# A new order of the query blocks in two attention stages of a hybrid decoder layer

## What was changed

The blocks of the fox and dsa units come in the order 7, 0, 6, 1, 5, 2, 4, 3 instead of 7, 6, 5, 4, 3, 2, 1, 0. The heads of a block stay together, and the sliding-window units keep their order. The numbers that count groups, which were worked out from the block, are now counted from the list of units; their values per position are as before.

```diff
--- before.py
+++ after.py
@@ -67,7 +67,7 @@
 
 
 U_FOX, U_SWA, U_DSA = 0, HEADS * TT, HEADS * TT + TT
-O_FOX, O_SWA, O_DSA = 0, 2 * TT, 3 * TT
+O_SWA, O_DSA = 2 * TT, 3 * TT
 
 
 MIX0 = 1
@@ -308,19 +308,23 @@
 
 
 
-        fox_units = [("fox", b, 2 * pair + j) for pair in range(2) for b in reversed(range(TT)) for j in range(2)]
+        mixed = [b for i in range(TT // 2) for b in (TT - 1 - i, i)]
+        fox_units = [("fox", b, 2 * pair + j) for pair in range(2) for b in mixed for j in range(2)]
         swa_units = [("swa", b, None) for b in range(TT)]
-        dsa_units = [("dsa", b, h) for b in reversed(range(TT)) for h in range(HEADS)]
+        dsa_units = [("dsa", b, h) for b in mixed for h in range(HEADS)]
         units = fox_units + swa_units + dsa_units
 
+        ends = [kind == "swa" or h in ((1, 3) if kind == "fox" else (HEADS - 1,)) for kind, b, h in units]
+
+        def groups_split(u):
+            return sum(end and kind != "swa" for end, (kind, b, h) in zip(ends[:u + 1], units))
+
         def group_of(u):
 
             kind, b, h = units[u]
-            if kind == "fox":
-                return O_FOX + h // 2 * TT + TT - 1 - b, h % 2 == 0, h % 2 == 1
-            if kind == "swa":
-                return O_SWA + b, True, True
-            return O_DSA + TT - 1 - b, h == 0, h == HEADS - 1
+            n = {"fox": 2, "swa": 1, "dsa": HEADS}[kind]
+            j = (h or 0) % n
+            return ends[:u].count(True), j == 0, j == n - 1
 
         def group_bank(u):
             return ps[:, 2 + group_of(u)[0] % 2, :]
@@ -1446,7 +1450,7 @@
                     dst, src = group_turned(u, y_s)
                     dve.tensor_copy(dst, src).then_inc(s_of, 1)
                 else:
-                    dve.wait_ge(s_o_hi, (g if kind == "fox" else g - TT) + 1)
+                    dve.wait_ge(s_o_hi, groups_split(u))
                     dst, src = group_turned(u, y_lo(1))
                     hi, _ = group_turned(u, y_hi(1))
                     dve.tensor_tensor(dst, src, hi.bitcast(F32), ALU.subtract).then_inc(s_of, 1)
```

## The program it belongs to

```python
def _fox(q, k, v, f_logit):            # 4 heads of 64
    F = jnp.cumsum(jax.nn.log_sigmoid(f_logit), axis=1)
    ...
    def blk(args):
        logits = einsum('bqhd,bkhd->bhqk', qb, k) * scale + Fq[..., None] - Ft[:, :, None, :]
        logits = jnp.where(causal, logits, -jnp.inf)
        p = jax.nn.softmax(logits, axis=-1)
        return jnp.einsum('bhqk,bkhd->bqhd', p, v)

def _dsa(q, k, v, qi, ki, wi, slopes):  # 4 heads, one shared key and value
    def blk(args):
        ...
        _, idx = lax.top_k(score, topk)         # 256 keys of each query
        logits = q . k[idx] * scale - slope * dist
        p = softmax(logits)
        return einsum('bhqk,bqkd->bqhd', p, v[idx])
```

## The kernel as it stood

| | |
|---|---|
| median of 3 runs | 1837.4 us (1834.18 to 1841.05) |
| the profiled execution's own time | 1835.78 us |
| span of the profiled execution | 1834.0 us |
| TensorE matmul busy | 1742.1 us (95%) |
| VectorE busy | 888.7 us (48%) |
| ScalarE busy | 592.0 us (32%) |
| TensorE's part of the chain that ended last | 89% |

### One profiled run, no edit

The page is one execution under the profiler, slowest core; times in us unless marked ns, Lnnn a source line. Parts: engine busy times, 40 slices in busy tenths (PEclk is TensorE's granted clock), DMA queues, the critical chain, the costliest instruction groups (busy, mean ns, idle before and its releaser), DMA issues.

```text
span 1834.0 us, 22463 instructions
## 1 busy us (share of the span) xinstructions
PE 1742.1 (95%) x8340; PEld 1454.7 (79%) x8340; DVE 888.7 (48%) x1576; ACT 592.0 (32%) x965; POOL 647.1 (35%) x363
## 2 busy tenths in 40 slices
PE   2999999999999999899999979999999999999996
PEld 2887878877888888797887768888888888888885
DVE  5615646469999999275754252221122122022116
ACT  2434234472232222364334473212122112211213
POOL 0521221004356565401884444224214322321424
PEclk9999999998999999999999989999999999999998
DMA  8121131011111111503764212112102111111202
GB/s 302 57 82 45 59 96 39 9 50 32 54 43 54 46 43 63 166 1 137 284 203 161 81 35 69 35 46 65 49 23 69 57 34 46 57 34 46 69 23 92
DMA packets 36292, 135.58 MB, mean 74 GB/s; under 512 B 4496, under 2 KB 4496, under 8 KB 36240
## 3 DMA queue, kind: packets, MB, share of 16 engines
q1 hardware_dynamic: 34000, 127.55, 20.6%
q0 software_dynamic: 2240, 7.34, 1.9%
HBM read 118.62 MB, written 9.96 MB: 70 GB/s over the span
## 4 chain that ended last, share of the span: by engine, by line
PE 89%; DVE 5%; ACT 3%; DMA 2%; issue 1%; POOL 1%; SPq 0%; DVEq 0%; ACTq 0%
PE ps L484 26%; PE ps L486 26%; PE ps L485 26%; PE ps L673 4%; PE ps L652 2%; PE ps L578 1%; PE ps L579 1%; DMA region_b<-in_w_ada 1%; DVE region_a L1569 1%; DVE h_t L1535 1%; ACT y_t L873 1%; ACT region_d L1030 0%; PE ps L684 0%; PE ps L504 0%; DVE region_a L1583 0%
## 5 line engine op out<-in xcount | busy, mean ns | idle before, releaser
L484 PE MATMUL ps<-h_t,w_t 128*128 128x512 f32 x1632 | 640.6, 392 | 6.1 <-POOL w_t L1107 2.4
L485 PE MATMUL ps<-h_t,w_t 128*128 128x512 f32 x1632 | 637.6, 391 | 0.0
L486 PE MATMUL ps<-h_t,w_t 128*128 128x512 f32 x1632 | 637.3, 391 | 0.0
L484 PEld LDWEIGHTS ps<-h_t,w_t 128*128 128x128 f32 x1632 | 308.0, 189 | 73.6 <-issue 4.0
L486 PEld LDWEIGHTS ps<-h_t,w_t 128*128 128x128 f32 x1632 | 307.8, 189 | 64.5
L485 PEld LDWEIGHTS ps<-h_t,w_t 128*128 128x128 f32 x1632 | 308.1, 189 | 64.1 <-issue 0.5
L1107 POOL TENSOR_TENSOR w_t<-raw,w_t 128x1280 fp32r<-128x1280 f32 (+1 forms) x67 | 183.2, 2734 | 251.3 <-ACT w_t L833 161.1
L1578 DVE TENSOR_TENSOR region_d<-ps,region_d 128x512 f32<-128x512 f32 x44 | 30.4, 692 | 439.8 <-PE ps L486 439.8
L1583 DVE TENSOR_TENSOR region_a<-ps,region_a 128x512 f32<-128x512 f32 x176 | 121.1, 691 | 109.5 <-PE ps L486 109.5
L1344 DVE MAX8 top<-region_b 128x8 f32<-128x384 f32 (+5 forms) x192 | 157.9, 882 | 17.3 <-issue 16.7
L1347 DVE MATCH_REPLACE8 region_b<-top,region_b 128x384 f32<-128x384 f32 (+5 forms) x192 | 166.1, 876 | 0.0
(11 more groups left out here) (184 smaller groups left out, 2182.2 us busy)
## 6 DMA issues: line engine op xcount, KB each, us to landing
raw<-in_w_ffn SPq DMA_DIRECT2D x66, 512.0 KB, 3.5
region_b<-in_w_ada SPq DMA_DIRECT2D x48, 512.0 KB, 4.4
raw<-in_w_gates SPq DMA_DIRECT2D x32, 640.0 KB, 3.9
raw<-in_w_z SPq DMA_DIRECT2D x18, 512.0 KB, 3.3
raw<-in_w_o SPq DMA_DIRECT2D x16, 512.0 KB, 3.6
region_a<-in_x SPq DMA_DIRECT2D x8, 512.0 KB, 11.7
mix_dram<-region_a SPq DMA_DIRECT2D x8, 512.0 KB, 6.0
region_a<-mix_dram SPq DMA_DIRECT2D x8, 512.0 KB, 6.6
```

The source lines that it names most:

```text
L484: pe.matmul(o, a_hi, m_hi, start=first, stop=False)
L485: pe.matmul(o, a_hi, m_lo, start=False, stop=False)
L486: return pe.matmul(o, a_lo, m_hi, start=False, stop=last)
```

## Expected

The prediction took TensorE to bound the kernel where the change acts. Border stalls of 6.3 us less 7.8 us won at stage ends gave -1.5 us, no change that matters: 1836 us, range 1828 to 1842 us.

## Measured

Slower: a run takes 0.85% more time than it did.

The new order is slower: 1852.54 us median (1852.02 to 1853.33) beside 1836.22 us for the order before, a ratio of 1.0085 with a 95% interval of 1.0072 to 1.0097. That is 16 us more, outside the forecast range of 1828 to 1842 us.

The account below looks back on a forecast made before the run.

Parts of the forecast that it names:

- 7.8 us won at the stage ends: Ends of the attention stages: 4.3 us of 7.3 us TensorE idle time won, plus 3.5 us of the clock's 5.1 us.
- 6.3 us lost at borders: Small-to-large block borders, three per head sweep: stalls of 0.8 us at six and 0.5 us at three.
- Its first step: Attention stages: TensorE is busy all the time in the middle; only five stretches at the ends leave it idle, 7.3 us.
- three windows at the stage ends: Stage ends with granted clock at 0.83, 0.94 and 0.72, together costing about 5.1 us; about 3.5 us taken as won.
- The prediction's slower case: All nine borders stall for the whole 2.3 us chain, same gain: about 1850 us; chance of slower 0.12.
- 0.8 us at each of six borders: Forgetting heads: estimated stall where a large unit's maximum waits for the small unit two places ahead to be turned.
- 4.3 us of idle time: Five stretches at stage ends: the part of 7.3 us TensorE idle time taken as won, about 3 us staying.
- The gain at the sliding window: Stage end with clock 0.83, costing about 1.7 us; part of the 5.1 us of which about 3.5 us is won.
- 0.5 us each: Sparse attention: estimated stall at each of three small-to-large borders, where two more logits lie between.
- The gain at the last end: End of the sparse attention, clock 0.72, costing about 2.8 us; part of the 5.1 us of which about 3.5 us is won.

## Review

### Why the prediction was wrong

The prediction was "no change that matters", 1836 us, as the sum of 7.8 us won at the stage ends and 6.3 us lost at borders. The kernel took 16 us more than before.

**The main cause is TensorE's clock at the start of the two stages of the forgetting heads, and the prediction had no term for it.** Its first step, that only the ends of the stages have gaps, was already wrong of the trace before. At the start of the first stage TensorE waited there for VectorE's maximum and ScalarE's exponential, 1.00 and 1.75 us, and the prediction counted that stage from about 269 us, behind both:

```profile
265.48 0.50 PE L578 MATMUL ps<-y_t,stack_a 128*128 128x512 f32 x1 [1.00 <-DVE mx L1479]
...
268.37 1.78 PE L652 MATMUL ps<-const,region_a 128*128 128x128 f32 x8 [1.75 <-ACT region_a L955]
```

The new order makes such gaps longer. After the first two units, block 7, the new order has units of block 0. TensorE issues logits two units ahead, so while the first unit goes through VectorE and ScalarE it had the logits of block 6 to do, and now has those of block 0, 0.5 us in place of 1.1 to 1.2 us. Its waits ahead of the first two turnings of the second stage grew from 0.30 and 0.41 us to 0.95 and 1.05 us, and in the first stage the wait ahead of the first turning from 1.75 to 2.38 us. Then the granted clock fell to 0.50 (1.2 GHz) and TensorE, busy almost without a break, worked at half speed from about 356 to 370 us; in the first stage from about 271 to 285 us. In the order before the second stage had no drop at its start and the first one of about 3 us. With 16 otherwise useless matmuls in those gaps and the new order unchanged, the clock stayed at 1.00, the two stages got 5.71 and 5.54 us shorter and the kernel went from 1852.54 to 1843.94 us. With two large blocks ahead of the first small one (7, 6, 0, 5, 1, 4, 2, 3) the clock held as well, and the kernel took 1840.26 us. In two executions in which the clock happened not to fall in the second stage, with the same order of its units and the same gaps, it took 78.35 and 78.42 us in place of 84.11 us. The Trainium skill, on the page "TensorE: Matmul & The Clock Gate" (Part 1, what is actually happening), says that the lower clock is the default and that activity releases the throttle; the trace agrees in that the clock was 0.81 and 0.51 in the two windows at and behind the gaps (350 to 370 us) and 1.00 in the same windows once the gaps were filled. It does not agree in that TensorE was busy for the whole of the second window, and the clock stayed at 0.51.

The prediction did read the clock, in three windows at the stage ends. It asked how much of those dips would go, and not where the new order would make a fresh one. The trace before had a warning: even with block 6 behind it, the first stage began with a clock of 0.51 from 270 to 272 us. The prediction's slower case, about 1850 us, lies near the measured time, but by another way, a full stall at every one of nine borders.

**In the forgetting heads borders and ends are measured only together, and come near what was forecast.** The prediction took 0.8 us at each of six borders, 4.8 us. Of the 4.3 us of idle time that it took as won, these ends would have about 2.2 us, an estimate by their part of the idle time (3.8 of 7.3 us); that leaves 2.6 us lost. With the order 7, 6, 0, 5, 1, 4, 2, 3, which has as many borders, the two stages together took 120.2 us, and 120.5 us in the trace of the order before. But that trace has two short dips of the clock, at the start of the first stage and at the sliding window. In another execution of the order before (only the sparse attention's bias pass, which comes later, was left out) the clock stayed at 1.00 at both places, and the two stages took 118.5 us:

```profile
270.00:280.00 10.00, 9.68 (x82) 9.07 (x80) 4.50 (x12) 7.11 (x12) 0.00 (x0) 1.00 0.01 2
...
380.00:390.00 10.00, 7.51 (x58) 5.95 (x58) 8.07 (x47) 8.60 (x35) 0.00 (x0) 1.00 0.01 2
```

So with the clock at full, borders less ends cost 1.7 us in that order, and 3.7 us in the new order with its gaps filled (122.2 us). The gain at the sliding window, where the clock rose from 0.83 to 1.00, came as forecast but is not shown to be the order's: the order before can stay at 1.00 there as well.

**The borders in the sparse attention were sized too low.** The prediction took 0.5 us each, 1.5 us, on the ground that two more logits of the large block lie in between. The stage got 4.0 us longer, net of what its end gained. VectorE makes two passes over each unit there (bias 1.08 us, maximum 1.09 us for block 6), one unit after the other and in order, with one buffer for the biased row. At the border it starts on the first large unit only when the last small ones are through, and in the chain of the trace after one can read two rounds of both passes in a row (L1423 is the bias, L1483 the maximum) before TensorE's next turnings (L656):

```profile
809.51 1.01 DVE region_a L1423
...
810.68 1.09 DVE region_a L1483
...
811.97 1.01 DVE region_a L1423
...
813.14 1.09 DVE region_a L1483
...
816.55 0.95 PE ps L656 x7
```

With the bias pass left out, the stage fell back to 81.47 us in the new order and stayed at 81.57 us in the order before, and TensorE's idle time in 8 us at the first border fell from 2.02 to 0.59 us. The prediction costed the maximum and the exponential of such a unit and left out the bias pass.

**The gain at the last end did not count, and is not shown to be the order's.** In the trace of the new order the clock behind the sparse attention stayed at 1.00 where it had been 0.72, and the first 24 matmuls of the next projection took 5.6 us in place of 7.1 us. But TensorE then waited 1.4 us for the weights that GpSimd splits, a wait that the order before did not have there, and from the first of these matmuls to the end both traces took as long (981.7 and 981.6 us). And in the execution with the gaps filled, with the same order in the sparse attention, the clock was 0.72 there again.

What stays open is why the clock fell at the second stage's gaps in one traced execution and not in two others, and why it stayed low for some 13 us in these stages, and for 3 us in the first stage before the change, while TensorE was busy throughout.

### What to carry to other kernels

Mixing large and small units to cover latency can cost more than it covers: at the start of a pipelined stage the work issued ahead is all that keeps TensorE busy, so put at least two large units first and the small ones behind them; here that took back 12.3 of 16 us. When a change moves a gap, look at the granted clock behind the gap's new place, not only at the old one: a wait longer by under a microsecond cost more than 5 us here. And where an engine runs in order with one buffer, as VectorE with its two passes here, sum all its passes over the first large unit behind a run of small ones.

### What was not expected of the hardware

- A drop of the clock held on under full load. In the new order TensorE was busy for the whole of 272 to 284 us at a clock of 0.50; in the order before a drop at the same stage was over after about 3 us.
- Whether the clock falls at a given gap varies between executions. Of three traced executions with the new order in the forgetting heads, one shows the drop in the second stage and two do not, behind the same gaps of 0.95 and 1.05 us; in the first stage all three show it, for about 13 us, 10 us and 10 us. With the new order in the forgetting heads alone the four times spread over 8 us (1841.55 to 1849.77 us); the fastest is one of the two without the second drop, and the others have no trace, so that the clock made the whole spread is not shown. With the new order throughout the four times lay within 1.3 us, and with the gaps filled within 2.1 us. The Trainium skill, on the page "TensorE: Matmul & The Clock Gate" (Part 1, what is actually happening), says that how many matmuls run at the lower clock when a kernel starts varies from run to run; here the traces show the like in the middle of a kernel.
